# Keyed scores as single F32 products, four up columns moved ahead of the first turn, low parts of x spread over the mix loop

**Profiler page.** How to read it: one execution, slowest core, us unless ns; L and a number is a source line. 1 busy time by engine, 2 the same in 40 slices (tenths; PEclk the granted TensorE clock), 3 DMA queues, 4 the chain that set the end, 5 groups by cost and what they waited for, 6 DMA issues and landing times.

```text
span 3252.6 us, 44876 instructions
## 1 busy us (share of the span) xinstructions
PE 3190.5 (98%) x15400; PEld 2739.8 (84%) x15400; DVE 2015.8 (62%) x3069; ACT 1291.5 (40%) x1948; POOL 1368.1 (42%) x670
## 2 busy tenths in 40 slices
PE   6999999999999999999999899999999999999999
PEld 4888888888888888888887677999999998888887
DVE  5653386513664063611229678899777687888887
ACT  3222343223332142422224663246757483333333
POOL 3444435443554444444444443466344343223221
PEclk9999999999999999999999899999999999999999
DMA  6554325532554222222322103256899889999997
GB/s 260 188 198 158 123 99 205 200 111 90 192 195 162 97 91 97 91 97 97 105 97 71 65 33 111 94 166 223 309 342 323 322 292 337 350 345 344 350 343 258
DMA packets 219995, 620.71 MB, mean 191 GB/s; under 512 B 22624, under 2 KB 88416, under 8 KB 217312
## 3 DMA queue, kind: packets, MB, share of 16 engines
q1 hardware_dynamic: 89296, 324.76, 29.0%
q10 hardware_dynamic: 93712, 160.11, 14.0%
q0 software_dynamic: 36864, 134.23, 11.8%
HBM read 572.88 MB, written 46.14 MB: 190 GB/s over the span
## 4 chain that ended last, share of the span: by engine, by line
issue 36%; PE 35%; POOL 18%; DVE 9%; ACT 1%; POOLq 0%; DMA 0%; ACTq 0%; DVEq 0%
POOL wlo L558 18%; PE bank L2308 5%; PE bank L2309 5%; PE bank L2310 5%; PE bank L1806 5%; PE bank L1808 4%; PE bank L1807 4%; PE bank L2267 3%; DVE qrstd L1435 1%; DVE prod L1699 1%; DVE is_pos L1696 1%; PE bank L2114 1%; DVE chosen L1704 1%; DVE cx L1457 0%; DMA ring<-u_rows_dram,cell_u 0%
## 5 line engine op out<-in xcount | busy, mean ns | idle before, releaser
L558 POOL TENSOR_TENSOR wlo<-raw,whi 128x1024 fp32r<-128x1024 f32 x382 | 984.3, 2580 | 1158.4 <-ACT whi L605 1157.7
L1806 PE MATMUL bank<-hhi,whi 128*128 128x512 f32 (+1 forms) x2672 | 991.5, 371 | 1.8 <-POOL wlo L558 1.8
L1808 PE MATMUL bank<-hhi,wlo 128*128 128x512 f32 (+1 forms) x2672 | 984.1, 368 | 0.0
L1807 PE MATMUL bank<-hlo,whi 128*128 128x512 f32 (+1 forms) x2672 | 983.9, 368 | 0.0
L605 ACT ACTIVATE whi<-raw 128x1024 fp32r<-128x1024 f32 x599 | 631.3, 1057 | 871.8 <-PE bank L1808 528.4
L1806 PEld LDWEIGHTS bank<-hhi,whi 128*128 128x128 f32 x2672 | 501.9, 188 | 68.0 <-issue 4.1
L1807 PEld LDWEIGHTS bank<-hlo,whi 128*128 128x128 f32 x2672 | 501.9, 188 | 65.1 <-issue 1.2
L1808 PEld LDWEIGHTS bank<-hhi,wlo 128*128 128x128 f32 x2672 | 501.6, 188 | 64.4
L1088 DVE CUSTOM_DVE_ANT_0 ada_raw<-ada_raw,cond_row 128x1024 f32<-128x1024 f32 x128 | 314.1, 2486 | 159.4 <-DMA ada_raw<-ada_dram 159.4
L1628 DVE TENSOR_TENSOR wlo<-raw,whi 128x1024 fp32r<-128x1024 f32 x217 | 265.3, 1222 | 155.0 <-ACT whi L605 154.4
L586 POOL DMA_INDIRECT ring<-u_rows_dram,cell_u x128 | 197.0, 1539 | 276.9 <-DVE dots L1640 260.0
(11 more groups left out here) (348 smaller groups left out, 4054.5 us busy)
## 6 DMA issues: line engine op xcount, KB each, us to landing
raw<-stream_dram SPq DMA_DIRECT2D x599, 512.0 KB, 3.4
ada_raw<-ada_dram ACTq DMA_DIRECT2D x128, 512.0 KB, 4.1
expert_acts<-act_out ACTq DMA_DIRECT2D x128, 192.0 KB, 4.7
act_in<-expert_acts ACTq DMA_DIRECT2D x128, 192.0 KB, 6.2
expert_weights<-spread ACTq DMA_DIRECT2D x16, 1024.0 KB, 12.0
g_ring<-expert_weights ACTq DMA_DIRECT2D x128, 128.0 KB, 5.3
first_raw<-ada_dram SPq DMA_DIRECT2D x8, 1024.0 KB, 18.3
x<-xin_dram ACTq DMA_DIRECT2D x1, 2048.0 KB, 9.8
```

What stands on the lines that cost most here:

```text
L558: pool.tensor_tensor(wlo[:, s, :, :], raw[:, s, :, :], whi[:, s, :, :].bitcast(F32), ALU.subtract).then_inc(lo_ready, 1)
L1806: pe.matmul(bank, whi[:, s, b, :], rhi, start=start, stop=False)
L1807: pe.matmul(bank, whi[:, s, b, :], rlo, start=False, stop=False)
L1808: return pe.matmul(bank, wlo[:, s, b, :], rhi, start=False, stop=stop)
```

**Old kernel.**

| what | value |
|---|---|
| median of three runs (lowest to highest) | 3254.77 us (3253.05 to 3260.02) |
| profiled execution: its own time, span | 3254.72 us, 3252.6 us |
| busy share: TensorE, VectorE, ScalarE, GpSimd | 98%, 62%, 40%, 42% |
| 1980 to 1990: TensorE busy, granted clock | 5.84 of 10 us, 0.79 |
| 1990 to 2000: TensorE busy, granted clock | 10.00 of 10 us, 0.87 |
| 2000 to 2110: TensorE, VectorE busy | 110.00, 93.48 of 110 us |
| 2110 to 2250: TensorE, VectorE busy | 137.35, 136.36 of 140 us |
| 2250 to 2690 (tables and gaps): TensorE, VectorE busy, DMA share | 440.00, 340.22 of 440 us, 0.91 |
| 2690 to 3252 (down): TensorE busy, DMA share | 555.63 of 562 us, 0.93 |
| writes of the tables (`expert_weights<-spread`): number, KB each, median to landing | 16, 1024, 12.0 us |
| first and last of their issues | 2342.1 and 2517.1 us |

**Reference program.**

```python
h = rms_norm_2(x, norm_ffn[l])                      # x: 512 tokens x 1024
x = x + peer_ffn(h, peer_w_query[l], peer_sub_keys[l], peer_u[l], peer_v[l])

def chunk(xc):                                      # 128 tokens
    q = jnp.einsum('td,dhk->thk', xc, w_query)
    q = q.reshape(TOKEN_CHUNK, PEER_HEADS, 2, PEER_HALF)
    s = jnp.einsum('thpk,hpnk->thpn', q, sub_keys).astype(jnp.float32)
    top_s, top_i = lax.top_k(s, PEER_TOPK)
    cand_s = top_s[:, :, 0, :, None] + top_s[:, :, 1, None, :]
    ...
    best_s, best_pos = lax.top_k(cand_s, PEER_TOPK)
    idx = jnp.take_along_axis(cand_i, best_pos, axis=-1)
    g = jax.nn.softmax(best_s, axis=-1)
    u = jnp.take(expert_u, idx, axis=0)
    v = jnp.take(expert_v, idx, axis=0)
    act = jax.nn.gelu(jnp.einsum('td,thkd->thk', xc, u))
    return jnp.einsum('thk,thkd->td', (g * act).astype(v.dtype), v)
```

**Change tried.** The scores are made as one product of two F32 factors where three F32R products of parts stood; the keys and queries are no longer split, and ScalarE only copies a query tile from its bank (the first two are read where VectorE wrote them). Four up columns go from the gap behind the second table to the first lead. The low parts of x are made inside the loop that makes x, four tiles behind, and the last one behind the reciprocal.

```diff
--- before.py
+++ after.py
@@ -123,8 +123,8 @@
 CHUNKS = P // TC
 DT = TT - 1
 TD = DT * P
-LEADS = (12, 8, 8, 8)
-GAPS = (16, 20, 8)
+LEADS = (16, 8, 8, 8)
+GAPS = (16, 16, 8)
 LEAD_AT = [sum(LEADS[:tt]) for tt in range(TT + 1)]
 CHUNK_AT = [LEAD_AT[TT] + CHUNKS * j + sum(GAPS[:j]) for j in range(DT)]
 assert CHUNK_AT[-1] + CHUNKS + GAPS[-1] == NK and all(n % 4 == 0 for n in LEADS + GAPS + (CHUNKS,))
@@ -286,11 +286,8 @@
     sq_round = place("sq_round", 205.75, [P, 4, P], F32R)
 
 
-    key_hi = place("key_hi", 124, [P, HP, NK], F32R)
-    key_lo = place("key_lo", 132, [P, HP, NK], F32R)
     key32 = place("key32", 140, [P, HP, NK], F32)
-    qt_hi = place("qt_hi", 148, [P, 2, T], F32R)
-    qt_lo = place("qt_lo", 152, [P, 2, T], F32R)
+    qt32 = place("qt32", 148, [P, 2, T], F32)
     top_v = place("top_v", 156, [P, PH, 2, TT, TOP], F32)
     top_i = place("top_i", 160, [P, PH, 2, TT, TOP], U32)
     top_b = place("top_b", 112, [P, PH, 2, TT, TOP], BF16)
@@ -443,10 +440,7 @@
     o_ready = sem("o_ready")
     rg_out = sem("rg_out")
     keys_landed = sem("keys_landed")
-    keys_hi = sem("keys_hi")
-    keys_ready = sem("keys_ready")
-    qthi_ready = sem("qthi_ready")
-    qt_ready = sem("qt_ready")
+    query_copied = sem("query_copied")
     scores_done = sem("scores_done")
     top_step = sem("top_step")
     sel_step = sem("sel_step")
@@ -920,8 +914,6 @@
                 act.activation(out_std[:, half, :], mean_kept[:, :] if half else psum[7][:, :], ACT.Sqrt, bias=S2("eps2")).then_inc(out_std_ready, 1)
             act.dma_start(key32[:, :, :], keys).then_inc(keys_landed, 16)
             hi(SEG["mix_out"][0] + LOOK)
-            act.wait_ge(keys_landed, 16)
-            act.activation(key_hi[:, :, :], key32[:, :, :], ACT.Copy).then_inc(keys_hi, 1)
             g0 = SEG["mix_out"][0]
             for c in range(KT):
                 if c:
@@ -937,12 +929,11 @@
                     hi(g0 + t + LOOK)
                 if 1 <= t < HP - 1:
                     hi(g0 + t + LOOK + 1)
-                act.wait_ge(pe_groups, g0 + t + 1)
                 if t >= 2:
-                    act.wait_ge(scores_done, t - 1)
-                else:
-                    act.wait_ge(pair_scaled, 2 * (DEFERRED.index(10) - 1) + t + 1)
-                act.activation(qt_hi[:, t % 2, :], psum[QUERY_BANK[t % 4]][:, :] if t >= 2 else q_scaled[:, t, :], ACT.Copy).then_inc(qthi_ready, 1)
+                    act.wait_ge(pe_groups, g0 + t + 1)
+                    if t >= 4:
+                        act.wait_ge(scores_done, t - 1)
+                    act.activation(qt32[:, t % 2, :], psum[QUERY_BANK[t % 4]][:, :], ACT.Copy).then_inc(query_copied, 1)
                 if t == 1:
                     act.wait_ge(h_turned, 1)
                     for half in range(2):
@@ -1554,13 +1545,14 @@
                 dve.scalar_tensor_tensor(x[:, g, :], x[:, g, :], S("final_g", g), sb, ALU.mult, ALU.add).then_inc(x_ready, 1)
                 if g:
                     add_square(10, g - 1)
-                if g == 2:
-                    dve.wait_ge(keys_hi, 1)
-                    dve.tensor_tensor(key_lo[:, :, :], key32[:, :, :], key_hi[:, :, :].bitcast(F32), ALU.subtract).then_inc(keys_ready, 1)
+                if g >= CT:
+                    scaled_low(10, g - CT)
             add_square(10, KT - 1)
-            for k in range(KT):
+            for k in range(CT, KT - 1):
                 scaled_low(10, k)
-            norm_rest(10)
+            inverse_root(10)
+            scaled_low(10, KT - 1)
+            norm_rest(10, rooted=True)
             scale_pair(10, (q_scaled[:, 0, :], q_scaled[:, 1, :]), (2, 3), SEG["query"][0] + 2)
             dve.wait_ge(pair_scaled, 2 * (DEFERRED.index(10) - 1) + 2)
             dve.tensor_copy(iota_b[:, :], sq_plain[:, IOTA, :]).then_inc(iota_ready, 1)
@@ -1593,13 +1585,9 @@
                     top(dve.max_index(ix[:, tt, 8:16], v[:, tt, 8:16], rest1[:, tt, :]))
                 assert tops[0] == 5 * TT * (t + 1)
 
-            for t in range(HP + 1):
-                if t < HP:
-                    dve.wait_ge(qthi_ready, t + 1)
-                    dve.tensor_tensor(qt_lo[:, t % 2, :], psum[QUERY_BANK[t % 4]][:, :] if t >= 2 else q_scaled[:, t, :], qt_hi[:, t % 2, :].bitcast(F32), ALU.subtract).then_inc(qt_ready, 1)
-                if t:
-                    tops_done()
-                    best_keys(t - 1)
+            for t in range(HP):
+                tops_done()
+                best_keys(t)
             tops_done()
 
             steps = [0]
@@ -2206,19 +2194,20 @@
 
             def keyed_scores(t):
 
-                pe.wait_ge(qt_ready, t + 1)
                 if t >= 2:
+                    pe.wait_ge(query_copied, t - 1)
                     pe.wait_ge(top_step, 5 * TT * (t - 1))
+                else:
+                    pe.wait_ge(pair_scaled, 2 * (DEFERRED.index(10) - 1) + t + 1)
+                queries = qt32 if t >= 2 else q_scaled
                 for tt in range(TT):
                     cols = slice(tt * P, (tt + 1) * P)
                     out = psum[2 + t % 2][:, cols]
-                    pe.matmul(out, qt_hi[:, t % 2, cols], key_hi[:, t, :], start=True, stop=False)
-                    pe.matmul(out, qt_hi[:, t % 2, cols], key_lo[:, t, :], start=False, stop=False)
-                    mm = pe.matmul(out, qt_lo[:, t % 2, cols], key_hi[:, t, :], start=False, stop=True)
+                    mm = pe.matmul(out, queries[:, t % 2, cols], key32[:, t, :], start=True, stop=True)
                 mm.then_inc(scores_done, 1)
 
             g0 = SEG["query"][0]
-            pe.wait_ge(keys_ready, 1)
+            pe.wait_ge(keys_landed, 16)
             deferred_pair(10, psum[2:4], g0)
             first_pair(psum[0:2], g0 + 2, tiles_before(SPLIT_NORMS, 10))
             keyed_scores(0)
@@ -2231,7 +2220,7 @@
                 if t < 6:
                     pe.wait_ge(pair_scaled, 2 * (DEFERRED.index(10) - 1) + t - 3)
                 else:
-                    pe.wait_ge(qt_ready, t - 3)
+                    pe.wait_ge(query_copied, t - 5)
                 row_group(psum[QUERY_BANK[t % 4]][:, :], g0 + t)
                 keyed_scores(t - 3)
 
```

**Forecast.** TensorE was taken to bound the kernel where the change acts. Savings of 7 us (scores), 3 us (norm) and 2 us (waits for the picks) sum to 12 us, giving 3243 us, range 3237 to 3250.

**Effect.** Change in run time: -0.53%.

The changed kernel takes 3236.87 us (median of six runs, 3234.84 to 3238.76) beside 3253.91 us of the kernel before in its runs: a ratio of 0.9947, 95% interval 0.9936 to 0.9958, or 17 us less. The profiled execution took 3237.41 us, its span is 3235.6 us. The forecast was 3243 us.

What follows compares the result with a forecast made beforehand.

Steps and rivals of the forecast that it cites:

- The scores: In the queries, single F32 products save 0.11 us per score block on TensorE, 7 us over 64 blocks.
- The norm: At the norm, the reciprocal comes some 2 us earlier, with up to 2.5 us more from the clock: 3 us.
- The waits for the picks: At the turns, four columns ahead of the first one remove TensorE's three waits for VectorE's picks: 2 us.
- The way to a slower kernel: Behind the second table, 16 columns may not cover its 8 MB write; ScalarE holds the third table some 20 us: 3263 us.

Runs made afterwards that it cites:

- the spread alone: The kernel before with only the low parts of x made in the loop and behind the reciprocal, keys and queries still split; 3250.12 us, ratio 0.998.
- the scores alone: The kernel before with only the single F32 score products, low parts of x and columns as before; 3251.32 us, ratio 0.9984.

**Why the forecast was right in its direction and 5 us short.**

**The main cause of the 17 us.** Where the change acts, from the last attention product to the first product of the down stage, TensorE needs 18.4 us less, 765.4 for 783.8 us: 7.5 us by cheaper scores, 7.7 us by a pause and a low clock at the norm that are gone, and 3.2 us behind the queries, 2.1 us of it three waits for the picks that are gone. About half of what the first two gain would be lost again without the four up columns that moved ahead of the first turn: with the columns put back, 7.4 us more are spent there.

**The scores, 7 us foretold: right.** The price of a single F32 product was read from another product of the same shape in the same kernel, and the queries took 7.5 us less. That TensorE bounds this stretch held too: VectorE, 16 subtractions lighter, is not the limit.

**The norm, 3 us foretold: this is the step that failed, by its size.** It measured 7.7 us. The forecast was the sum of 2 us for a shorter wait and 1 us for the clock. It had the reciprocal of the norm some 2 us earlier, since five of the eight low parts of x no longer stand ahead of it but those in the loop would delay the last squares by an operation or two. Counted from the last attention product the reciprocal came 5.8 us earlier (46.1 for 51.9 us), and TensorE's wait of 4.16 us behind it went altogether. The five low parts alone are some 5.4 us of VectorE's time there, 7.52 less 2.07 us. A delay is real by itself: with the spread alone, and the keys still split, TensorE waited 1.5 us for the last squares (0.6 us before) and 0.6 us for the last x, and the norm gained 5.4 us and not 7.7. But the same change takes the keys' low part, 2.28 us, out of the same loop, in which VectorE works without a pause, and the reciprocal comes 2.1 us earlier than with the spread alone. The forecast did not count that subtraction; it named only the 16 of the queries, as VectorE work that bounds nothing. It also left the clock half out: it allowed up to 2.5 us and took 1. In the kernel before, the products behind the wait of 4.16 us start 0.43 us apart for some 5 us, and 0.23 us later on; in the changed kernel they start 0.23 us apart from the second on, and from the first of them to the first score 11.0 us pass for 13.5. So the clock's part was some 2.5 us, all that the forecast allowed for it. With the spread taken out of the changed kernel, idle products in the wait alone gave 1.5 us, where fewer products had been slow: the pause costs its own length and then the clock.

**The waits for the picks, 2 us foretold: 3.2 us, near in size, by another mechanism.** The forecast had gains of TensorE alone turn into longer waits for the picks, since VectorE is busy without a break, and four columns in front of the first turn to cover them. In the steps of the trace the waits did grow: the cheaper scores alone gained 7.4 us at the queries and lost 5.4 us behind them, the spread alone gained 5.4 us at the norm and lost 4.5 us. But they did not grow with the gain: the first turn waited 5.6 us whether TensorE had gained 5 us ahead of it (the spread alone), 8 us (the scores alone) or 15 us (both). The picks start with the last scores and so move forward with them; what lengthened the wait is that they take longer, 76.6 us for 72.1 from the last score to the first turn, with the same instructions. The instructions that are longer lie beside GpSimd's subtractions. And the columns behind a wait of 5.61 us start at the low clock. So the four columns are worth 7.4 us, not 2: in the changed kernel the picks take 78.6 us, and TensorE comes to the turn after 87.5.

**The way to a slower kernel** did not come about: TensorE is busy for 440.00 of 440 us in the tables and gaps, so writing the second table ended in time in a gap of 16 columns. The time missed the range by a hair, 3236.87 us for a lower end of 3237, but for a reason: the terms of the norm and of the picks were both taken too small.

**What stays open.** How much of the spread reaches the end. With the columns moved, the medians with and without it were 3236.03 and 3238.42 us in the same session, 2.4 us apart with runs that overlap, where the steps of the trace have 5.7 us. With the columns put back, they were 3242.4 and 3251.32 us, 8.9 us apart without an overlap, where the steps have 8.4. And the spread alone is 6.2 us faster than the kernel before (ratio 0.998, 0.997 to 0.999), where the steps leave 0.8. Behind the first product of the down stage executions of one kernel differ by 4 us, with a wait there of 2.2 us in one and 3.9 us in the other; whether a part of the change has a hand in this is not shown. So the parts of the gain are those of the trace; the times bear out their sum, 18.4 us by the steps for 17 us. That GpSimd's work makes the picks longer is read from the rows alone.

**What to carry to other kernels.**

Price a pause of the engine that sets the pace at its length and the low clock behind it; here 4.2 us of wait cost 5.7 us, and 7.2 us where the clock stayed low for longer. When a change moves work into a loop and takes other work out of the same loop, book both, even on an engine that is not the limit, and look where the chain through that loop ends. And before you shorten one engine, find where it next meets the other, and ask whether the other's chain keeps its length: here, by the steps of the trace, each of two gains of 5 to 7 us was mostly lost at the first turn when made alone, and independent work put in front of the meeting point kept them both.

**What the runs showed of the hardware.**

Some of VectorE's instructions take longer by what GpSimd does beside them: `prod` 1.23 or 3.31 us, `is_pos` with the running numbers 2.29 or 4.42 us, and `cell_v`, 128x128, 0.29 us in the kernel before and 2.38 us in the changed one; the long ones began while one of GpSimd's low parts ran, and `TENSOR_REDUCE` took 2.29 us in both kernels. Where VectorE began first it kept its short time: `is_pos` took 2.29 us from 2130.61 in the kernel before, though GpSimd's next low part began at 2130.91. The Trainium skill, page "SBUF — State Buffer", section "Who interferes with whom", says that a VectorE instruction with two SBUF inputs contends with a GpSimd instruction that reads SBUF, and a reduction doesn't; these rows agree, with some 2.1 us for each of the three. For a chain of VectorE work beside a GpSimd loop this means that its length hangs on where the two meet: the same chain of picks took 72.1, 76.6 and 78.6 us in three kernels.

TensorE fell to its lower level, 1.2 GHz, in waits of 4.2 and 5.6 us (granted clock 0.50 from 1986 to 1990 us in the kernel before), and stayed there for 6 products of 512 columns behind the wait of 4.2 us in one execution, for 12 behind the same wait in the kernel before, and for 14 with the scores alone. With ten products that nobody reads in the wait of 4.2 us, the products behind it started 0.24 us apart from the second on, as at 2.4 GHz. The Trainium skill, page "TensorE: Matmul & The Clock Gate", section "What's actually happening", says that "activity releases the throttle"; the run with the idle products agrees, by the 1.5 us that it gained at the norm.
